# Another order for ScalarE and VectorE within each pair of attention heads

### Which function is being tuned?

```
s = q @ k.T * scale + bias_or_mask      # 256 x 256, causal: 128x128 and 128x256 here
p = exp(s - max(s)); p = p / sum(p)     # times a multiplicity mask in ssd, times a gate in mix1
o = p @ v
y = concat(o, ...) @ w_out
```

### What was edited?

ScalarE's exponentials of one item become a function. In a round of pair m, ScalarE did: both exponentials, slot, heads of pair m-2, turned weights of pair m-1 (two copies), slot. Now, where no slot stands at item 2m, it does: heads of pair m-2, first exponentials, the two copies, second exponentials, slot. Where a slot stands there: first exponentials, slot, heads, the two copies, second exponentials, slot. On VectorE the heads' low half comes right behind the maxima where no slot stands at item 2m, and stays behind the inverses where one does. No instruction is added or taken away.

```diff
 def attention_scalar(act, c, a, gate=None):
+    def exps(i):
+        s = a.score(c, i)
+        act.wait_ge(*c.by(a.s, "maxima", i))
+        ...
+        x.then_inc(*c.act.at((a.s, "exps", i)))
+
     for m in range(a.items // 2):
-        for i in (2 * m, 2 * m + 1):
-            s = a.score(c, i)
-            act.wait_ge(*c.by(a.s, "maxima", i))
-            ...
-            x.then_inc(*c.act.at((a.s, "exps", i)))
-        if 2 * m in a.slots[0]:
+        slot = 2 * m in a.slots[0]
+        if slot:
+            exps(2 * m)
             attention_slot_feed(act, c, "act", a, a.slots[0][2 * m], gate)
         if m >= 2:
             attention_heads_scalar(act, c, a, m - 2)
+        if not slot:
+            exps(2 * m)
         if m >= 1:
             attention_p_scalar(act, c, a, 2 * m - 2)
             attention_p_scalar(act, c, a, 2 * m - 1)
+        exps(2 * m + 1)
         if 2 * m + 1 in a.slots[0]:
             attention_slot_feed(act, c, "act", a, a.slots[0][2 * m + 1], gate)
@@ attention_vector
         if 2 * m in a.slots[0]:
             attention_slot_feed(dve, c, "dve", a, a.slots[0][2 * m], None)
+        if m >= 2 and 2 * m not in a.slots[0]:
+            attention_heads_vector(dve, c, a, m - 2)
         for i in (2 * m, 2 * m + 1):
             s = a.score(c, i)
             dve.wait_ge(*c.by(a.s, "exps", i))
             ...
-        if m >= 2:
+        if m >= 2 and 2 * m in a.slots[0]:
             attention_heads_vector(dve, c, a, m - 2)
```

More of the change, by code:

```diff
@@ L941, in attention_scalar @@
 def attention_scalar(act, c, a, gate=None):
-    for m in range(a.items // 2):
-        for i in (2 * m, 2 * m + 1):
-            s = a.score(c, i)
-            act.wait_ge(*c.by(a.s, "maxima", i))
[L946 to L951, removed]
-            x.then_inc(*c.act.at((a.s, "exps", i)))
-        if 2 * m in a.slots[0]:
+    def exps(i):
+        s = a.score(c, i)
+        act.wait_ge(*c.by(a.s, "maxima", i))
+        for n, (lo, hi) in enumerate(((0, 128), (128, 384))):
+            if a.mult is None:
+                x = act.activation(s[:, lo:hi], s[:, lo:hi], ACT.Exp, bias=a.stat(c, i, n, 1),
+                                   accum_out=a.stat(c, i, 2 + n, 1))
+            else:
+                x = act.activation(s[:, lo:hi], s[:, lo:hi], ACT.Exp, bias=a.stat(c, i, n, 1))
+        x.then_inc(*c.act.at((a.s, "exps", i)))
+    for m in range(a.items // 2):
+        slot = 2 * m in a.slots[0]
+        if slot:
+            exps(2 * m)
             attention_slot_feed(act, c, "act", a, a.slots[0][2 * m], gate)
```

### What did one profiled run look like?

How to read it: one execution, slowest core, us unless ns; L and a number is a source line. 1 busy time by engine, 2 the same in 40 slices (tenths; PEclk the granted TensorE clock), 3 DMA queues, 4 the chain that set the end, 5 groups by cost and what they waited for, 6 DMA issues and landing times.

```text
span 3508.6 us, 56837 instructions
## 1 busy us (share of the span) xinstructions
PE 3230.1 (92%) x22490; PEld 2889.9 (82%) x22490; DVE 2442.0 (70%) x4135; ACT 1675.3 (48%) x2677; POOL 504.1 (14%) x353
## 2 busy tenths in 40 slices
PE   4669999999997878999999998998999989999899
PEld 4559987798996747988789998988978989798698
DVE  5668999977766756999976655547775545587654
ACT  2244455544453445445544444445654444465543
POOL 0028700000000045920000000000140000011300
PEclk9789999999999989999999999999999999999999
DMA  6535445577776312545556664564345655554365
GB/s 219 159 109 163 157 135 172 169 234 259 240 230 207 124 31 93 185 128 157 169 184 218 195 188 153 182 190 148 119 132 150 185 153 185 160 156 136 103 185 169
DMA packets 161110, 581.71 MB, mean 166 GB/s; under 512 B 19024, under 2 KB 21072, under 8 KB 160720
## 3 DMA queue, kind: packets, MB, share of 16 engines
q1 hardware_dynamic: 156528, 569.66, 51.9%
q10 hardware_dynamic: 3744, 7.85, 0.6%
q0 software_dynamic: 576, 0.57, 0.1%
HBM read 576.44 MB, written 1.05 MB: 165 GB/s over the span
## 4 chain that ended last, share of the span: by engine, by line
PE 83%; DVE 10%; ACT 3%; issue 2%; DMA 1%; ACTq 0%; POOL 0%; DVEq 0%
PE P L679 22%; PE P L1722 21%; PE P L1747 20%; PE P L704 12%; PE P L1708 2%; DVE LOW L486 2%; DVE mix_a L785 1%; PE P L662 1%; DVE ssd_a L2516 1%; DVE ACC L530 1%; PE P L875 1%; ACT HI L473 0%; DVE mix_a L530 0%; PE P L562 0%; DVE STAT L999 0%
## 5 line engine op out<-in xcount | busy, mean ns | idle before, releaser
L486 DVE TENSOR_TENSOR LOW<-RING,HI 128x1024 fp32r<-128x1024 f32 x882 | 1069.5, 1226 | 332.1 <-ACT HI L473 331.0
L473 ACT ACTIVATE HI<-RING 128x1024 fp32r<-128x1024 f32 x988 | 1030.9, 1053 | 235.8 <-DMA RING<-in_fdB 59.8
L679 PE MATMUL P<-HTH,HI 128*128 128x256 f32 x2400 | 362.9, 294 | 37.9 <-ACT HI L473 16.2
L679 PE MATMUL P<-HTH,LOW 128*128 128x256 f32 x2400 | 348.5, 289 | 34.9 <-DVE LOW L486 34.8
L679 PEld LDWEIGHTS P<-HTH,HI 128*128 128x128 f32 x2400 | 322.0, 197 | 53.8 <-issue 24.1
L679 PEld LDWEIGHTS P<-HTH,LOW 128*128 128x128 f32 x2400 | 317.9, 197 | 41.2 <-DVE LOW L486 41.2
L679 PE MATMUL P<-HTL,HI 128*128 128x256 f32 x2400 | 348.7, 290 | 0.0
L679 PEld LDWEIGHTS P<-HTL,HI 128*128 128x128 f32 x2400 | 321.3, 199 | 0.1
L1722 PE MATMUL P<-HTH,HI 128*128 128x256 f32 x2048 | 299.2, 286 | 2.0 <-ACT HI L473 2.0
L1722 PE MATMUL P<-HTL,HI 128*128 128x256 f32 x2048 | 291.1, 285 | 0.0
L486 POOL TENSOR_TENSOR LOW<-RING,HI 128x1024 fp32r<-128x1024 f32 x106 | 278.5, 2646 | 73.9 <-ACT HI L473 73.7
(11 more groups left out here) (404 smaller groups left out, 4992.9 us busy)
## 6 DMA issues: line engine op xcount, KB each, us to landing
RING<-in_pu SPq DMA_DIRECT2D x256, 512.0 KB, 3.6
RING<-in_pv SPq DMA_DIRECT2D x256, 512.0 KB, 3.6
RING<-in_ada SPq DMA_DIRECT2D x96, 512.0 KB, 3.9
RING<-in_fgA SPq DMA_DIRECT2D x44, 512.0 KB, 3.7
RING<-in_fuA SPq DMA_DIRECT2D x44, 512.0 KB, 3.7
RING<-in_fdA SPq DMA_DIRECT2D x44, 512.0 KB, 4.0
RING<-in_fgB SPq DMA_DIRECT2D x44, 512.0 KB, 3.6
RING<-in_fuB SPq DMA_DIRECT2D x44, 512.0 KB, 3.7
```

The source lines that it names most:

```text
L473: act.activation(c.his[i % NHL], c.raw[m % NR], ACT.Copy).then_inc(*c.hi.at(("hi", m)))
L486: eng.tensor_tensor(c.low[m % NR], c.raw[m % NR], c.his[i % NHL].bitcast(F32), ALU.subtract).then_inc(*sig.at(("lo", m)))
L679: m = pe.matmul(ps[:, 0:256], w[:, k * 128:k * 128 + 128], c.ht[h][:, k, :], start=i == 0 and k == 0, stop=i == 2 and k == 7)
```

### How fast was the old version?

| what | before |
|---|---|
| median of 3 runs | 3513.39 us (3513.27 to 3514.91) |
| profiled execution, its own time | 3510.36 us |
| its span | 3508.6 us |
| granted TensorE clock, mean | 0.963 |
| PE (TensorE matmul) busy | 3230.1 us, 92% |
| DVE (VectorE) busy | 2442.0 us, 70% |
| ACT (ScalarE) busy | 1675.3 us, 48% |
| POOL (GpSimd) busy | 504.1 us, 14% |
| chain that ended last | PE 83%, DVE 10%, ACT 3% |

### What happened to the run time?

The kernel needs nearly the same time, 0.32% less.

| what | before | after |
|---|---|---|
| median of 9 runs | 3513.39 us (3510.49 to 3521.47) | 3502.92 us (3500.89 to 3508.92) |
| ratio | | 0.9968, 95% interval 0.9958 to 0.9978 |
| profiled execution, its own time | 3510.36 us | 3508.92 us |
| its span | 3508.6 us | 3507.1 us |
| granted TensorE clock, mean | 0.963 | 0.962 |

The kernel became faster by 10.5 us, 0.32%. The execution that was profiled after the change is the slowest of its nine, so the spans differ by 1.5 us only. They have to be read stage by stage.

The account below looks back on a forecast made before the run. Outside the attention loops it took TensorE, 92% busy, as fixing the time. Its terms, 6.3 - 0.6 + 0.5, made about 6 us of 3513.4, so 3507.5 us, with 3501 to 3514 us in 8 cases of 10.

Parts of the forecast that it names:

- The main cause: mix1's odd pairs: heads copied ahead of the exponentials, low half behind the maxima, so next scores start about 1.3 us earlier.
- the scores could start 1.3 us earlier: mix1's odd pairs: next scores about 1.3 us earlier once the heads' copy precedes the exponentials; not all of it counts.
- the odd pair keeps 0.5 us: mix1: 0.5 us of the 1.3 us left, after the copies' delay and VectorE's finishing that head before masking.
- the even pair gains 0.4 us: mix1: 0.4 us, some 0.1 us from the turned weights' copy alone, but earlier scores also start TensorE work earlier.
- The price of the copies between the exponentials: mix1's odd pairs: second exponentials (about 0.9 us) stand behind two copies of turned weights (0.85 us).
- seven such double pairs: mix1: seven double pairs, an odd and an even pair each, give 6.3 us.
- the first pairs give 0.6 us back: mix1's first pairs, where the weights are late, give 0.6 us of the gain back.
- mix0 gains 0.5 us: mix0: two pairs can gain, 0.5 us in all.
- the way named for a slower kernel: Some 18 pairs: second exponentials wait for GpSimd's weights, turn and copy, 0.5 us each, 3522 us; slower by over 0.2%: 0.14.
- ssd0 and ssd1 come out within 0.5 us either way: ssd0 and ssd1: nothing in the first five pairs, TensorE busy; the last three are VectorE's, within 0.5 us either way.
- the rest of the kernel can't move: Outside the four attention loops: the kernel keeps its 92% busy TensorE and can't move.
- the attention loops are a twentieth of it: mix0, mix1, ssd0 and ssd1: the only loops the change acts in, roughly a twentieth of the span.

### Why was the prediction right, and where it missed?

The prediction was 3507.5 us, about 6 us faster, with a range of 3501 to 3514 us; the kernel took 3502.92 us, 10.5 us faster. The side and the stage were right, the size was short, and several of its terms missed. That the total fell into the range is in part luck: mix0's loss of 3.4 us and the gains of 3.4 us in ssd0 and ssd1, neither of them foreseen, cancel in the attention stretches.

The main cause is the one it named: in mix1, TensorE's next scores wait for the bank that the finished heads hold, and it comes free when VectorE has made their low half. Before, both engines did this behind the pair's exponentials, and TensorE waited 2.22 us for it; now that wait is 0.45 us (with 0.60 us more for GpSimd in the middle of the turn), and mix1's attention takes 93.6 us in place of 103.9 us. With the heads' part alone (copies of turned weights put back behind both exponentials) it took 92.9 us, and with the copies moved but the heads' part left out 116.1 us, a part of that for a lower clock. With the change made in mix1 alone the kernel was 9.0 us below the kernel before. mix1's 10.2 us are five whole double pairs (an odd pair and the even one behind it) with 4.9 us for the order, two of them with 3.1 us more for TensorE's clock, 1.6 us in the first pairs and 0.6 us at the end.

Said in the prediction, point by point:

- That the scores could start 1.3 us earlier, of which the odd pair keeps 0.5 us, and the even pair gains 0.4 us. The sum, 0.9 us for two pairs, was right (11.04 us became 10.05 us), but the split wasn't: the odd pair gained 0.98 us (5.19 to 4.21), the even pair nothing (5.85 us before and after). The even pair is TensorE's: scores, slot, products and turn follow each other, and the copy of the turned weights goes right behind the turn. An earlier start moves it whole and doesn't shorten it. The price of the copies between the exponentials is there as forecast, but is 0.5 us rather than 0.8 us: with the copies behind both exponentials the odd pair takes 3.72 us.
- That there are seven such double pairs. The scores wait 2.22 us for the heads' bank six times, with five whole double pairs between; at 0.99 us each they give 4.9 us, not 6.3.
- That the first pairs give 0.6 us back. They gave nothing back: from the first scores to the fifth it took 19.07 us before and 17.46 us after, 1.6 us less. The waits at the very start are the same (8.35 us to the third scores in both), and each of the next two pairs is already shorter.
- The term that was left out, and the largest miss in mix1: two of the double pairs took 12.6 us before, and take 10.05 us now, which is 3.1 us more in the two of them than the 0.99 us that the others gained. Their slot of the output projection ran at a lower granted clock. The stretches of before, with TensorE's busy time first and its granted clock behind POOL's:

```profile
1272.00:1283.00 11.00, 8.47 (x60) 5.74 (x60) 7.06 (x23) 6.76 (x23) 5.93 (x9) 1.00 0.16 48
1283.00:1296.00 13.00, 10.14 (x62) 7.00 (x63) 7.24 (x23) 7.18 (x24) 6.37 (x10) 0.87 0.14 42
...
1307.00:1320.00 13.00, 10.44 (x66) 7.28 (x68) 7.09 (x22) 6.84 (x23) 6.36 (x9) 0.87 0.13 42
```

  and of after:

```profile
1278.00:1288.00 10.00, 8.66 (x60) 5.73 (x60) 6.87 (x24) 6.61 (x23) 5.99 (x8) 1.00 0.18 52
1288.00:1298.00 10.00, 8.65 (x60) 5.73 (x60) 6.87 (x23) 6.63 (x24) 5.99 (x8) 1.00 0.18 54
```

  A mean of 1.00 is 2.4 GHz throughout; 0.87 is a stretch with some of its time at 1.2 GHz. TensorE was busy 8.5 of 11 us ahead of the first fall, and is busy 8.7 of 10 us now. The low clock doesn't come back in mix1's steady pairs in any of the three kernels that have the heads' part (the whole change, the heads' part alone, the whole change in mix1 alone), and the kernel with the copies moved alone had a mean of 0.88 there. That the shorter idle times keep the clock up fits all four, each from one execution. It is argued and not shown: no run changed the idle time with all else held, and four of six slots kept the full clock before the change too, behind the same idle times. The Trainium skill, "TensorE: Matmul & The Clock Gate", section "A second HAM failure mode: psum-queue depth-cycling", tells of a kernel where short idle times between matmul groups, with PSUM banks going round, switch the clock to and fro. Here too the granted clock fell and came back, behind two of six waits of 2.22 us.
- That mix0 gains 0.5 us. It lost 3.4 us. This is the step that failed outright: the way named for a slower kernel, second exponentials that wait for the turn and its copy, is real, but in mix0. After the change the chain of waits there runs through it twice over:

```profile
210.71 0.34 PE P L861 x3
211.05 0.02 issue
211.07 0.36 ACT mix_a L926
211.43 0.03 issue
211.46 0.49 ACT mix_a L926
211.94 0.88 ACT mix_a L947 x4
212.82 0.02 issue
212.84 0.18 DVE STAT L1020
213.02 0.02 issue
213.04 0.35 DVE mix_a L1270
213.39 0.03 issue
213.42 1.29 DVE LOW L486
214.71 0.04 issue
214.76 1.20 PE P L704 x4
```

  Turn, copies, exponentials, inverse, low half of the next weight tile, slot. Before, the same stretch of the chain had no such detour:

```profile
210.59 0.65 PE P L861 x6
211.24 2.78 PE P L704 x12
214.02 0.42 PE P L1131 x4
```

  In mix0 most slots stand at odd items, right behind the turn, and VectorE makes the tile for them behind the second exponentials. In mix1 the slots stand ahead of the turn. With the copies put back mix0 took 45.6 us (47.0 before), with the copies moved alone 51.2 us. So the heads' part gains 1.35 us in mix0, and the copies' place costs 4.8 us (50.4 against 45.6 us), each from one execution.
- That ssd0 and ssd1 come out within 0.5 us either way. From the sixth scores to the product of the last pair but one both took 16.9 us before and 15.9 us after, a gain of 1.0 us each: this product waits for copies that no longer stand behind the last exponentials. With the copies put back it was 17.2 us. Most of the rest of ssd1's 2.5 us is the clock: the slots behind that product took 7.04 us before and 5.79 us after. Of these slots the low clock struck one of two executed in the kernel before, one of two with the heads' part alone, both with the old order in ssd, and none of four where the copies stood between the exponentials.
- That the rest of the kernel can't move, and that the attention loops are a twentieth of it. They took 288 us of 3509, a twelfth. And the clock's gain in ssd1 doesn't last: in the feed-forward layer behind it the mean granted clock was 1.00 before (3318 to 3328) and is 0.75 after (3314 to 3324), and from the first square behind ssd1 to the end it took 200.8 us before and 202.9 us after. In the two kernels with the slots behind ssd1 at the low clock this last stretch took 200.7 and 200.8 us, in the three with those slots at the full clock 202.2 to 202.9 us. So of ssd1's 2.5 us only 0.3 us are left at the end of the traced execution.

So the measured 10.5 us are a term that was right per double pair but counted for seven in place of five (mix1's steady pairs), a missing one (the clock, 3.1 us in mix1; its 1.25 us in ssd1 were lost again behind it), gains in mix1's first pairs and in ssd (1.6 and 2 us) that were taken as a loss and as nothing, and mix0 with the wrong sign.

### What carries over to other kernels?

Where buffers go round in a fixed order, look for what gives each one back, and put that ahead of work that nobody waits for next: one copy and one subtraction of 0.4 us each, moved past 2 us of exponentials, gave 1.5 us in every second pair (5.19 to 3.72 us) where nothing else was moved. Don't put work that waits for another engine ahead of work that is ready on the same queue: the same edit did both, and the second half took back 0.5 us of each 1.5 us, and cost 4.8 us in the stage where its wait came late (50.4 against 45.6 us). A change to a shared loop is to be costed in every stage that uses it, each with its own places for the interleaved work.

### What did the runs show of the hardware?

The granted clock fell in some executions of the same slots and not in others: two slots of the output projection, 24 matmuls in ssd's closing, took 5.79 us at a granted clock of 1.00 and 6.70 to 7.34 us where it was lower. In all six cases where they kept the full clock, the layer behind them had a mean clock of 0.75 to 0.87 in ten of its first twenty us (in one of the other four as well), so a slot that keeps its clock isn't yet time won. And single waits of 4.5 to 6.7 us for a 512 KB weight tile stood twice in one traced execution's chain and six times in another's. Single executions of one and the same kernel lay between 3495.12 and 3510.56 us; that such waits are the reason is likely and not shown, as one execution of each kernel was traced. Either way a difference of 10 us is better read from the stages' spans than from two whole spans.
